# A hybrid recurrent decoder trunk: HGRN2 gate preprocessing in half-sequence slices

## The chip, the cores and the metric

The kernel runs on the eight cores of one Trainium2 chip. Every core takes one of the eight prompt sequences (2048 tokens) and 16 of the 128 decode samples, with the same weights; the cores do not exchange anything. The metric is the device time of the slowest core, in microseconds (us).

Each core has five engines, each with its own queue of instructions that it takes in order: TensorE (PE), VectorE (DVE), ScalarE (ACT), GpSimd (POOL) and SyncE (SP). They wait for each other by semaphores.

## The reference

Two layers and a final RMSNorm. Layer 0 holds an RG-LRU and a Mamba-2 branch, and the change does not touch it. Layer 1 is HGRN2, with 16 heads of 128 x 128 state. What it computes, cut to the core:

```python
def layer_c(h, p, s_c, lb, ...):
    u = rmsnorm(h, norm_w) @ w_in
    q, fx, v, gate = split(u)
    g = logaddexp(log(lb), log1p(-lb) + log_sigmoid(fx))   # log of the forget gate
    k = (1.0 - lb) * sigmoid(-fx)
    o, new_c = hgrn2_scan(q * DK_C ** -0.5, k, v, g, s_c)
    o = o * rsqrt(mean(o * o) + EPS)                        # per head
    h = h + (o * c_norm_w * silu(gate)) @ w_out
    return per_layer_embed(h, p, ple_w, ple_g), new_c

# hgrn2_scan, per head and chunk, with bcum the running sum of g in the chunk:
#   o = (q * exp(bcum)) @ S  +  causal(q, k, exp(bcum_t - bcum_s)) @ v
#   S = exp(b_last) * S + (k * exp(b_last - bcum)).T @ v
```

So per head a running sum of log gates over the tokens gives the factors exp(bcum) for q and exp(-bcum) for k; products of the scaled q and k give the attention inside a chunk; and a state of 128 x 128 goes from chunk to chunk.

## The kernel before, in words

**Tiling.** Features lie on the 128 partitions, tokens on the free axis. The 2048 tokens are taken in two passes of 1024 (`ps_i`); the first pass has the 16 decode samples as columns 1024 to 1039 besides. Layer 1 (`layer1`) takes the 16 heads in four groups of four (`h4`). A group loads four weight blocks, projects v for all its heads (`vtm`), and then runs four generators `head_gen`, one for each head.

**Order of the work.** Nothing schedules at run time: the order in which the program issues instructions is the order on each engine. `run_streams` takes generators in turns, each from one `yield` to the next. At most two are alive (`max_active`), and a new one starts when the last has made `skew` = 1 step, so a pair of heads, A and B, advances with B one step behind A. When A is done the next head starts, and B ends one step later. Two sets of buffers alternate between the heads.

**One head before the change** has these steps:
- three projection steps of 16 matmuls of 512 columns each (f, q, gate), evacuated by ACT: Sigmoid into `sg`, a copy into `qraw`, Silu into `sgate`;
- logarithm of the gate over all columns on ACT into `gg`; on DVE the scaling that makes k out of `sg` (L183 is the helper's line), and the running sum over 1024 columns into `Bc` (L880);
- on DVE two copies of the sums at the middle and the end of the eight chunks of 128 tokens (`sc1`), the subtraction that centres the sums in each chunk (`gg`), and five small operations for the chunks' decay factors (`sc2`);
- on ACT exp of `sc2` into `sce` and of `gg` into `Bc`; on DVE `qt` = q times that;
- on ACT exp of -`gg` into `Bc`; on DVE `kt` = k times that;
- then for each half of four chunks (`HC` = 4): matmuls of `kt` and `qt`, the masking into `c_At` on DVE, transposes of `kt`, copied by ACT into `c_ktm`; matmuls that give the chunks' state terms, copied into `c_kv`; the state chain on DVE, for each chunk a scaled bf16 copy of the state (`c_Sbf`), its decay and the addition of the chunk's term (`Sc`), 12 instructions in all; and the output matmuls, copied by ACT into `gg`;
- the samples (first pass only), and two steps for the head norm, its factor and the gate.

Semaphores are taken per buffer, not per part of one: a write to some columns of `gg`, `Bc`, `qt` or `kt` is ordered against all readers of the buffer. ACT needs a function table for each kind of function. A load (ACT_TABLE_LOAD) is put in by the compiler where the kind changes; Ln and Exp follow each other without one in the trace.

## Time and profile before

| | |
|---|---|
| median of 3 runs | 3318.55 us (3316.22 to 3409.28) |
| the profiled execution, its own time | 3313.19 us |
| span on its cores | 3300.0 to 3311.8 us |
| PE, DVE, ACT busy (share of the span) | 56%, 48%, 43% |
| heads in all | 2 passes x 16, in 16 pairs |

The page is that of the slowest core as the profiler chose it; the views by time and by group are those of core 1, whose span is 3311.8 us. Times in them are microseconds from the span's start. Busy shares are averages over stages of different kinds, so a single pair of heads is read in order of time.

### The profile page before, as it was taken

The page shows a single profiled execution, that of the slowest core. Times are in us where ns is not written, and L with a number is a line of the kernel's source. Part 1 is how long each engine was busy: PE and PEld are TensorE (multiplying, and loading weights), DVE is VectorE, ACT ScalarE, POOL GpSimd, SP SyncE. Part 2 cuts the span into 40 slices and gives each one's busy share as a digit, 9 for nine tenths or more (in the row PEclk, how much of TensorE's full clock was granted, in tenths as well). Part 3 has the DMA queues.
Part 4 walks back from the last instruction along what each step waited for, and adds up shares of the span by engine and source line. Part 5 has one row for each costly group of instructions (what it writes and reads, how often), then busy time and mean ns, then how long its engine had stood idle before and what let it go on. Part 6 is the DMA issues. An engine that isn't in the chain of part 4 may idle for free.

```text
span 3311.0 us, 34338 instructions; the slowest of 8 cores (3300.0 to 3311.8 us)
## 1 busy us (share of the span) xinstructions
PE 1864.4 (56%) x10054; PEld 926.5 (28%) x10054; DVE 1578.9 (48%) x2897; ACT 1438.2 (43%) x2444; POOL 77.6 (2%) x97
## 2 busy tenths in 40 slices
PE   3557655315754545646437554756568554846574
PEld 2223333212322222323223321323233222322232
DVE  1554555455455355453563345353543546364644
ACT  1353444442455553355552345344433544354422
POOL 1000000000000000000000000000000000000000
PEclk9778767557766765767558677867678776867687
DMA  6006101244414233242122400611033122221202
GB/s 122 0 1 89 26 14 26 51 134 106 73 26 82 59 72 74 34 89 64 51 58 45 128 1 1 99 16 26 7 51 51 12 40 39 39 34 18 33 13 73
DMA packets 188092, 163.60 MB, mean 49 GB/s; under 512 B 9043, under 2 KB 178271, under 8 KB 187590
## 3 DMA queue, kind: packets, MB, share of 16 engines
q0 software_dynamic: 87408, 84.97, 18.2%
q1 hardware_dynamic: 100502, 76.44, 8.0%
q8 instruction: 85, 1.39, 0.2%
q14 instruction: 97, 0.79, 0.1%
HBM read 210.89 MB, written 35.80 MB: 75 GB/s over the span
## 4 chain that ended last, share of the span: by engine, by line
PE 43%; DVE 27%; ACT 15%; issue 10%; DMA 4%; DVEq 1%; ACTq 0%; SPq 0%; POOL 0%; POOLq 0%
PE pb L189 40%; PE pb L192 3%; ACT L169 3%; DVE Sc L186 2%; DVE c_Sbf L182 2%; DVE Sc L182 2%; DVE c_B L880 1%; DVE c_g L178 1%; DMA xin<-xp 1%; DVE xnT L186 1%; DVE Wt L178 1%; DVE yy L178 1%; DVEq L58 1%; ACT c_B L169 1%; DVE xdt L178 1%
## 5 line engine op out<-in xcount | busy, mean ns | idle before, releaser
L189 PE MATMUL pb<-xnT,wb 128*128 128x512 bf16 (+1 forms) x3680 | 728.8, 351 | 50.3 <-ACT xnT L172 18.8
L189 PEld LDWEIGHTS pb<-xnT,wb 128*128 128x128 bf16 x3680 | 320.1, 100 | 453.1 <-issue 133.5
L169 ACT ACT_TABLE_LOAD x193 | 247.6, 1283 | 384.2 <-PE pb L189 277.6
L189 PE MATMUL pb<-mixT,wb 128*128 128x512 bf16 (+1 forms) x1280 | 251.5, 357 | 40.4 <-DVE mixT L178 33.2
L189 PE MATMUL pb<-wb,xnT 128*128 128x512 bf16 (+1 forms) x816 | 230.6, 443 | 19.5 <-DVE xnT L186 19.5
L183 DVE TENSOR_SCALAR c_sg<-c_sg,dv 128x1040 f32<-128x1040 f32 (+1 forms) x32 | 26.1, 817 | 357.4 <-ACT c_g L169 357.4
L189 PE MATMUL pb<-c_qt,c_kt 128*128 128x128 bf16 x256 | 39.0, 306 | 254.9 <-ACT c_B L169 199.5
L178 DVE TENSOR_TENSOR hT<-hT,pb 128x512 f32<-128x512 f32 x160 | 93.5, 585 | 148.4 <-PE pb L189 144.0
L189 PEld LDWEIGHTS pb<-mixT,wb 128*128 128x128 bf16 x1280 | 111.3, 101 | 181.0 <-issue 72.9
L189 PEld LDWEIGHTS pb<-wb,xnT 128*128 128x128 bf16 (+1 forms) x816 | 89.2, 110 | 154.1 <-issue 89.1
L189 PE MATMUL pb<-c_qt,c_Sbf 128*128 128x128 bf16 x256 | 68.3, 282 | 110.9 <-DVE c_Sbf L182 110.9
L169 ACT ACTIVATE c_sg<-pb 128x512 f32<-128x512 f32 x160 | 82.3, 514 | 72.1 <-PE pb L189 65.0
L172 ACT CAST vtm<-pb 128x512 bf16<-128x512 f32 x64 | 37.4, 585 | 161.1 <-PE pb L189 161.1
L172 ACT COPY c_g<-pb 128x512 f32<-128x512 f32 x64 | 37.5, 585 | 160.6 <-PE pb L189 160.6
L186 DVE SCALAR_TENSOR_TENSOR Sc<-c_kv,c_sce,Sc 128x128 f32<-128x128 f32 x256 | 90.0, 351 | 27.2 <-DVE Sc L182 0.2
L189 PE MATMUL pb<-ax,dgA 128*128 128x512 bf16 x128 | 41.5, 482 | 103.7 <-DVE tailA L175 62.7
L189 PEld LDWEIGHTS pb<-c_qt,c_kt 128*128 128x128 bf16 x256 | 25.4, 135 | 263.0 <-issue 263.0
L178 DVE TENSOR_TENSOR plesg<-plesg,pb 128x512 f32<-128x512 f32 (+1 forms) x80 | 46.7, 584 | 93.6 <-PE pb L189 90.9
L169 ACT ACTIVATE c_B<-c_g 128x1024 f32<-128x1024 f32 x64 | 67.2, 1049 | 47.5 <-DVE c_sc L175 47.4
L182 DVE TENSOR_SCALAR Sc<-Sc,c_sce 128x128 f32<-128x128 f32 x256 | 73.4, 287 | 28.6 <-DVE c_Sbf L182 1.4
L192 PE MATMUL pb<-identB,ynb 128*128 128x128 bf16 x128 | 17.7, 288 | 119.6 <-DVE ynb L182 113.8
L169 ACT ACTIVATE plesg<-pb 128x512 f32<-128x512 f32 (+1 forms) x80 | 41.1, 514 | 96.9 <-PE pb L189 70.7
(256 smaller groups left out, 3440.7 us busy)
## 6 DMA issues: line engine op xcount, KB each, us to landing
wb<-c_w_in POOLq DMA_DIRECT2D x32, 1024.0 KB, 12.8
wb<-ab_w_in POOLq DMA_DIRECT2D x22, 1024.0 KB, 13.8
xin<-xp SPq DMA_DIRECT2D x4, 2048.0 KB, 9.9
wb<-ab_w_out POOLq DMA_DIRECT2D x8, 1024.0 KB, 10.6
wb<-ple_gate POOLq DMA_DIRECT2D x8, 1024.0 KB, 10.2
bss<-s_S SPq DMA_DIRECT2D x8, 1024.0 KB, 5.1
hs_S0a<-sc SPq DMA_DIRECT2D x16, 512.0 KB
hs_S0b<-sc SPq DMA_DIRECT2D x16, 512.0 KB, 7.4
```

What stands on the lines that cost most here:

```text
L58: self.eng[e].wait_ge(h, v)
L169: return C.op("act", lambda: S_.activation(out=out, in_=in_, func=func, **kw), R, W)
L172: return C.op("act", lambda: S_.copy(out=out, in_=in_), R, W)
L178: return C.op("dve", lambda: V.tensor_tensor(out=out, in0=in0, in1=in1, op=op), R, W)
L182: return C.op("dve", lambda: V.tensor_scalar(out=out, in0=in0, scalar1=s1, scalar2=None, op0=op0), R, W)
L183: return C.op("dve", lambda: V.tensor_scalar(out=out, in0=in0, scalar1=s1, scalar2=s2, op0=op0, op1=op1), R, W)
L186: return C.op("dve", lambda: V.scalar_tensor_tensor(out=out, in0=in0, scalar=scalar, in1=in1, op0=op0, op1=op1), R, W)
L189: return C.op("pe", lambda: nc.tensor.matmul(out, lhsT=lhsT, rhs=rhs, start=start, stop=stop), R, W, inc=True)
L192: return C.op("pe", lambda: nc.tensor.transpose(out, in_, ident), R, W, inc=True)
L880: C.op("dve", lambda: V.tensor_tensor_scan(out=Bc.ap[:, 0:TH], data0=onesF.ap[:, 0:1].to_broadcast([128, TH]), data1=gg.ap[:, 0:TH], initi ...
```

## The change

The preparation of the gates (logarithm, scaling, running sum, centring, decay factors, the two exponentials, `qt` and `kt`), which was done once per head over 1024 columns ahead of the two halves, is put into the loop over the halves and done there on 512 columns. The second half's running sum starts from the last sum of the first half (`sc1`). The columns of the samples get their own logarithm and scaling. The exponential of the decay factors is three instructions of four columns in each half instead of one of 24 columns, and is issued one step earlier than before. The number of steps of a head goes up by four.

```diff
--- before.py
+++ after.py
@@ -875,32 +875,46 @@
                         act(sgate.ap[:, t0:t0 + tn], pb[:, 0:tn], AF.Silu, [pbb], [sgate.b])
                     proj_fm(wg[0], wg[1], fc, xnT.ap, xnT.b, ncols, ev_g)
                     yield
-                    act(gg.ap[:, 0:n], sg.ap[:, 0:n], AF.Ln, [sg.b, dv.b], [gg.b], scale=omc, bias=lbc)
-                    ts(sg.ap[:, 0:n], sg.ap[:, 0:n], nomc, omc, ALU.mult, ALU.add, [sg.b, dv.b], [sg.b])
-                    C.op("dve", lambda: V.tensor_tensor_scan(out=Bc.ap[:, 0:TH], data0=onesF.ap[:, 0:1].to_broadcast([128, TH]),
-                                                             data1=gg.ap[:, 0:TH], initial=0.0, op0=ALU.mult, op1=ALU.add),
-                         [cbuf, gg.b], [Bc.b])
-                    yield
-                    B3 = Bc.ap[:, 0:TH].rearrange("p (j t) -> p j t", t=128)
-                    vcopy(sc1.ap[:, 0:8], B3[:, :, 63], [Bc.b], [sc1.b])
-                    vcopy(sc1.ap[:, 8:16], B3[:, :, 127], [Bc.b], [sc1.b])
-                    tt(gg.ap[:, 0:TH].rearrange("p (j t) -> p j t", t=128), B3, sc1.ap[:, 0:8].unsqueeze(2).to_broadcast([128, NCH, 128]),
-                       ALU.subtract, [Bc.b, sc1.b], [gg.b])
-                    vcopy(sc2.ap[:, 0:1], sc1.ap[:, 0:1], [sc1.b], [sc2.b])
-                    tt(sc2.ap[:, 1:8], sc1.ap[:, 1:8], sc1.ap[:, 8:15], ALU.subtract, [sc1.b], [sc2.b])
-                    vcopy(sc2.ap[:, 8:9], sc1.ap[:, 8:9], [sc1.b], [sc2.b])
-                    tt(sc2.ap[:, 9:16], sc1.ap[:, 9:16], sc1.ap[:, 8:15], ALU.subtract, [sc1.b], [sc2.b])
-                    tt(sc2.ap[:, 16:24], sc1.ap[:, 8:16], sc1.ap[:, 0:8], ALU.subtract, [sc1.b], [sc2.b])
-                    yield
-                    act(sce.ap[:], sc2.ap[:], AF.Exp, [sc2.b], [sce.b])
-                    act(Bc.ap[:, 0:TH], gg.ap[:, 0:TH], AF.Exp, [gg.b], [Bc.b])
-                    stt(qt.ap[:, 0:TH], qraw.ap[:, 0:TH], qscale, Bc.ap[:, 0:TH], ALU.mult, ALU.mult, [qraw.b, Bc.b], [qt.b])
-                    yield
-                    act(Bc.ap[:, 0:TH], gg.ap[:, 0:TH], AF.Exp, [gg.b, qt.b], [Bc.b], scale=-1.0)
-                    tt(kt.ap[:, 0:TH], sg.ap[:, 0:TH], Bc.ap[:, 0:TH], ALU.mult, [sg.b, Bc.b], [kt.b])
-                    yield
+                    HW = HC * 128
+                    if has_s:
+                        sl_ = slice(TH, TH + NS)
+                        act(gg.ap[:, sl_], sg.ap[:, sl_], AF.Ln, [sg.b, dv.b], [gg.b], scale=omc, bias=lbc)
+                        ts(sg.ap[:, sl_], sg.ap[:, sl_], nomc, omc, ALU.mult, ALU.add, [sg.b, dv.b], [sg.b])
                     for hf in range(NCH // HC):
-                        c0 = hf * HC * 128
+                        c0 = hf * HW
+                        cw = slice(c0, c0 + HW)
+                        j0 = hf * HC
+                        act(gg.ap[:, cw], sg.ap[:, cw], AF.Ln, [sg.b, dv.b], [gg.b], scale=omc, bias=lbc)
+                        ts(sg.ap[:, cw], sg.ap[:, cw], nomc, omc, ALU.mult, ALU.add, [sg.b, dv.b], [sg.b])
+                        init = 0.0 if hf == 0 else sc1.ap[:, 8 + j0 - 1:8 + j0]
+                        C.op("dve", lambda: V.tensor_tensor_scan(out=Bc.ap[:, cw], data0=onesF.ap[:, 0:1].to_broadcast([128, HW]),
+                                                                 data1=gg.ap[:, cw], initial=init, op0=ALU.mult, op1=ALU.add),
+                             [cbuf, gg.b, sc1.b], [Bc.b])
+                        yield
+                        B3 = Bc.ap[:, cw].rearrange("p (j t) -> p j t", t=128)
+                        vcopy(sc1.ap[:, j0:j0 + HC], B3[:, :, 63], [Bc.b], [sc1.b])
+                        vcopy(sc1.ap[:, 8 + j0:8 + j0 + HC], B3[:, :, 127], [Bc.b], [sc1.b])
+                        tt(gg.ap[:, cw].rearrange("p (j t) -> p j t", t=128), B3, sc1.ap[:, j0:j0 + HC].unsqueeze(2).to_broadcast([128, HC, 128]),
+                           ALU.subtract, [Bc.b, sc1.b], [gg.b])
+                        if hf == 0:
+                            vcopy(sc2.ap[:, 0:1], sc1.ap[:, 0:1], [sc1.b], [sc2.b])
+                            tt(sc2.ap[:, 1:HC], sc1.ap[:, 1:HC], sc1.ap[:, 8:8 + HC - 1], ALU.subtract, [sc1.b], [sc2.b])
+                            vcopy(sc2.ap[:, 8:9], sc1.ap[:, 8:9], [sc1.b], [sc2.b])
+                            tt(sc2.ap[:, 9:8 + HC], sc1.ap[:, 9:8 + HC], sc1.ap[:, 8:8 + HC - 1], ALU.subtract, [sc1.b], [sc2.b])
+                        else:
+                            tt(sc2.ap[:, j0:j0 + HC], sc1.ap[:, j0:j0 + HC], sc1.ap[:, 7 + j0:7 + j0 + HC], ALU.subtract, [sc1.b], [sc2.b])
+                            tt(sc2.ap[:, 8 + j0:8 + j0 + HC], sc1.ap[:, 8 + j0:8 + j0 + HC], sc1.ap[:, 7 + j0:7 + j0 + HC], ALU.subtract,
+                               [sc1.b], [sc2.b])
+                        tt(sc2.ap[:, 16 + j0:16 + j0 + HC], sc1.ap[:, 8 + j0:8 + j0 + HC], sc1.ap[:, j0:j0 + HC], ALU.subtract, [sc1.b], [sc2.b])
+                        for r0 in (0, 8, 16):
+                            act(sce.ap[:, r0 + j0:r0 + j0 + HC], sc2.ap[:, r0 + j0:r0 + j0 + HC], AF.Exp, [sc2.b], [sce.b])
+                        yield
+                        act(Bc.ap[:, cw], gg.ap[:, cw], AF.Exp, [gg.b], [Bc.b])
+                        stt(qt.ap[:, cw], qraw.ap[:, cw], qscale, Bc.ap[:, cw], ALU.mult, ALU.mult, [qraw.b, Bc.b], [qt.b])
+                        yield
+                        act(Bc.ap[:, cw], gg.ap[:, cw], AF.Exp, [gg.b, qt.b], [Bc.b], scale=-1.0)
+                        tt(kt.ap[:, cw], sg.ap[:, cw], Bc.ap[:, cw], ALU.mult, [sg.b, Bc.b], [kt.b])
+                        yield
                         pa, pab = bank()
                         for jj in range(HC):
                             cs = slice(c0 + jj * 128, c0 + (jj + 1) * 128)
```

On ACT, in a pair of heads of the second pass, from the end of the projections to the first half's matmuls. `c_sg` to `c_g` is the logarithm, `c_sce` the exponential of the decay factors (`c_sc_279` is head A's set, `c_sc_294` head B's), `c_B` from `c_g` an exponential. Before:

```order
L172 CAST c_qraw<-pb 128x512 x2
L169 ACTIVATE c_g<-c_sg,dv 128x1024
L169 ACTIVATE c_sgate<-pb 128x512 x2
L169 ACTIVATE c_g<-c_sg,dv 128x1024
L169 ACTIVATE c_sce<-c_sc_279 128x24
L169 ACTIVATE c_B<-c_g 128x1024 x2
L169 ACTIVATE c_sce<-c_sc_294 128x24
L169 ACTIVATE c_B<-c_g 128x1024
L172 COPY c_ktm<-pb 128x512
L169 ACTIVATE c_B<-c_g 128x1024
```

and with the change:

```order
L172 CAST c_qraw<-pb 128x512 x2
L169 ACTIVATE c_g<-c_sg,dv 128x512
L169 ACTIVATE c_sgate<-pb 128x512 x2
L169 ACTIVATE c_sce<-c_sc_279 128x4 x3
L169 ACTIVATE c_g<-c_sg,dv 128x512
L169 ACTIVATE c_B<-c_g 128x512
L169 ACTIVATE c_sce<-c_sc_294 128x4 x3
L169 ACTIVATE c_B<-c_g 128x512 x2
L172 COPY c_ktm<-pb 128x512
L169 ACTIVATE c_B<-c_g 128x512
```

The three `c_sce` instructions of A now stand ahead of B's logarithm, and B's ahead of A's second exponential. Behind the first half's output copies the same sequence of logarithm, `c_sce` and exponentials comes once more, for the second half.

On DVE, in the same pair, between the state chains of the first half (`c_Sbf`, `Sc`) and those of the second. Before:

```order
L182 TENSOR_SCALAR c_Sbf<-Sc,c_sce 128x128
L182 TENSOR_SCALAR Sc<-Sc,c_sce 128x128
L186 SCALAR_TENSOR_TENSOR Sc<-c_kv,c_sce,Sc 128x128
L178 TENSOR_TENSOR c_At<-pb,mle 128x512 x2
L182 TENSOR_SCALAR c_Sbf<-Sc,c_sce 128x128
```

and with the change:

```order
L186 SCALAR_TENSOR_TENSOR Sc<-c_kv,c_sce,Sc 128x128
L183 TENSOR_SCALAR c_sg<-c_sg,dv 128x512
L890 SCALAR_TENSOR_TENSOR c_B<-onesF,c_sc,c_g 128x512
L175 COPY c_sc<-c_B 128x4 x2
L178 TENSOR_TENSOR c_g<-c_B,c_sc 128x512
L178 TENSOR_TENSOR c_sc_279<-c_sc 128x4 x3
L183 TENSOR_SCALAR c_sg<-c_sg,dv 128x512
L890 SCALAR_TENSOR_TENSOR c_B<-onesF,c_sc,c_g 128x512
L186 SCALAR_TENSOR_TENSOR c_qt<-c_qraw,c_B 128x512
L175 COPY c_sc<-c_B 128x4 x2
L178 TENSOR_TENSOR c_g<-c_B,c_sc 128x512
L178 TENSOR_TENSOR c_sc_294<-c_sc 128x4 x3
```

Two `c_At` multiplications stood between the chains of B's first and A's second half. Now the scaling, the running sum (here L890), the copies, the centring and three small operations of A and of B stand there, followed by `kt`, `qt` and `c_At` of both.

## Rows read from the trace of the kernel before

**Rows 1.** The page, its first part: busy us, share of the span, instructions.

```profile
PE 1864.4 (56%) x10054; PEld 926.5 (28%) x10054; DVE 1578.9 (48%) x2897; ACT 1438.2 (43%) x2444; POOL 77.6 (2%) x97
```

**Rows 2.** PE in order of time: start, us, engine, line, operation [idle before <-releaser].

```profile
2554.33 20.88 PE L189 MATMUL pb<-xnT,wb 128*128 128x512 bf16 x96
2589.49 0.59 PE L189 MATMUL pb<-c_qt,c_kt 128*128 128x128 bf16 x4 [14.28 <-ACT c_B L169]
...
2618.58 21.67 PE L189 MATMUL pb<-xnT,wb 128*128 128x512 bf16 x90
```

**Rows 3.** Windows: length; PE, PEld, DVE, ACT, POOL busy; clock, DMA share, GB/s.

```profile
2575.10:2594.90 19.80, 2.72 (x21) 1.90 (x20) 16.38 (x26) 10.58 (x14) 0.00 (x0) 0.58 0.00 0
2594.90:2615.50 20.60, 9.43 (x62) 5.75 (x62) 15.85 (x51) 7.62 (x13) 0.00 (x0) 0.50 0.00 0
```

**Rows 4.** DVE in order of time, the same pair of heads.

```profile
2575.15 0.81 DVE L183 TENSOR_SCALAR c_sg<-c_sg,dv 128x1024 f32<-128x1024 f32 x1 [35.44 <-ACT c_g L169]
...
2578.27 0.45 DVE L175 COPY c_sc<-c_B 128x8 f32<-128x8 f32 x2
2578.82 1.22 DVE L178 TENSOR_TENSOR c_g<-c_B,c_sc 128x1024 f32<-128x1024 f32 x1
...
2580.21 0.17 DVE L178 TENSOR_TENSOR c_sc<-c_sc 128x7 f32<-128x7 f32 x1
2580.48 0.15 DVE L175 COPY c_sc<-c_sc 128x1 f32<-128x1 f32 x1
2580.74 0.44 DVE L178 TENSOR_TENSOR c_sc<-c_sc 128x7 f32<-128x7 f32 x2
2581.12 0.81 DVE L183 TENSOR_SCALAR c_sg<-c_sg,dv 128x1024 f32<-128x1024 f32 x1
...
2588.01 1.23 DVE L178 TENSOR_TENSOR c_kt<-c_sg,c_B 128x1024 bf16<-128x1024 f32 x1
...
2592.24 1.23 DVE L178 TENSOR_TENSOR c_kt<-c_sg,c_B 128x1024 bf16<-128x1024 f32 x1 [0.97 <-ACT c_B L169]
...
2594.91 0.28 DVE L182 TENSOR_SCALAR c_Sbf<-Sc,c_sce 128x128 bf16<-128x128 f32 x1
...
2604.62 1.31 DVE L178 TENSOR_TENSOR c_At<-pb,mle 128x512 bf16<-128x512 f32 x2
2605.84 0.28 DVE L182 TENSOR_SCALAR c_Sbf<-Sc,c_sce 128x128 bf16<-128x128 f32 x1
```

**Rows 5.** Groups by line and shape: count, busy us, mean ns, idle before.

```profile
L169 ACT ACT_TABLE_LOAD x193 | 247.6, 1283 | 385.3 <-PE pb L189 277.2 <-DVE dtt L178 66.5 <-DVE vt L175 22.4
...
L880 DVE TENSOR_TENSOR_SCAN c_B<-onesF,c_g 128x1024 f32<-128x1024 f32 x32 | 73.1, 2284 | 0.0
...
L178 DVE TENSOR_TENSOR c_At<-pb,mle 128x512 bf16<-128x512 f32 x64 | 43.1, 688 | 13.5 <-PE pb L192 13.4
...
L178 DVE TENSOR_TENSOR c_g<-c_B,c_sc 128x1024 f32<-128x1024 f32 x32 | 39.2, 1225 | 3.3
```

**Rows 6.** ACT in order of time, the same pair.

```profile
2573.80 1.24 ACT L169 ACTIVATE c_g<-c_sg,dv 128x1024 f32<-128x1024 f32 x1
...
2576.36 1.29 ACT L169 ACTIVATE c_sgate<-pb 128x512 bf16<-128x512 f32 x2
2577.66 1.28 ACT L169 ACT_TABLE_LOAD   x1
...
2581.27 0.22 ACT L169 ACTIVATE c_sce<-c_sc 128x24 f32<-128x24 f32 x1 [1.07 <-DVE c_sc L178]
2581.40 1.04 ACT L169 ACTIVATE c_B<-c_g 128x1024 f32<-128x1024 f32 x1
```

**Rows 7.** ACT in order of time, start of the program.

```profile
22.40 1.28 ACT L169 ACT_TABLE_LOAD   x1 [22.40 <-DVE vt L175]
23.69 0.21 ACT L169 ACTIVATE dv<-vt 128x8 f32<-128x8 f32 x1
23.99 0.21 ACT L169 ACTIVATE dv<-dv 128x8 f32<-128x8 f32 x1
```

## The prediction

> **What bounds the kernel now.** No engine is busy throughout: PE shows 56% of the span, DVE 48%, ACT 43% [rows 1]. So the stage that is changed has to be read by itself. I first looked at the windows of one pair of heads of the second pass, then at the rows of PE, DVE and ACT in it, in order of time.
>
> On PE the pair has three parts [rows 2]: 96 projection matmuls end at 2575.2, PE then sits idle for 14.28 us until the first matmul on qt and kt at 2589.49, and the next pair's projections start at 2618.58. The reader should see that the 43 us between 2575.2 and 2618.6 belong to DVE and ACT. In the two windows of this stretch DVE is busy 16.38 of 19.80 us and 15.85 of 20.60, while PE has 2.72 and 9.43 and a granted clock of 0.58 and 0.50, the latter its lower level of 1.2 GHz [rows 3]. What DVE leaves free in the second window, 4.75 us over 51 instructions, are gaps of about 0.1 us between instructions that depend on each other. DVE takes its instructions in order and cannot put anything in there.
>
> DVE's order in the pair, heads A and B [rows 4]: A's preparation from 2575.15; B's from 2581.12; the multiplications that give kt at 2588.01 and 2592.24; then the state chains of the first half, four chunks of A from 2594.91 and four of B, ended by 2604.62; two c_At multiplications; and from 2605.84 the state chains of the second half. Waits for ACT within the preparation are short (0.97 us before B's kt). Two state chains of one half take 2604.62 - 2594.91 = 9.7 us.
>
> **The change, part by part.** Nothing is removed in kind. Each head's logarithm, scan, subtraction, exponentials and two multiplications are cut in halves, and the second half's are issued behind the first half's output copy. The order on DVE puts A's and B's second-half preparation behind *both* first-half state chains, in the place where two c_At multiplications stood. It is not issued among matmuls of the other head that could fill PE: the two streams are one step apart, so both prepare at the same time. I price one pair of the second pass.
>
> *Lengths.* A DVE multiplication of 512 columns takes 0.688 us and a subtraction of 1024 takes 1.225 [rows 5], so an instruction has about 0.15 us that do not shrink, and half of an operation of length d costs (d + 0.15)/2: scan 2.284 to 1.22, the scaling of sg 0.81 to 0.48, qt, kt and the subtraction to 0.69. On ACT, 24 columns take 0.22 and 1024 take 1.04 [rows 6], so 512 columns fewer save 0.42: the exponential goes to 0.63, the logarithm (1.24) to 0.82. From A's scaling to its subtraction there are 3.67 us now (2575.15 to 2578.82, [rows 4]); with the halves of scaling and scan 2.28, of which the two copies are 0.55 (2578.27 to 2578.82). From the subtraction to the end of the last small operation there are 2.36 (2578.82 to 2581.18); this becomes 1.82 in the first half, and 1.27 in the second, which has two small operations fewer at 0.27 each (2580.21 to 2580.48).
>
> *First half.* A's logarithm ends 0.42 earlier, at 2574.62, and DVE starts at 2574.72 (0.1 us to hand over, as now). A's small factors are ready 4.10 later, at 2578.82. Now ACT's order matters. Before, B's logarithm came ahead of A's factors c_sce and was done at 2580.2 (2577.66, a load of 1.28 and 1.24), while DVE was still busy with A [rows 6]. In the change c_sce of A stands ahead of B's logarithm, and there are three of them. They wait for DVE, and the table load, which in these rows always stands right before the first function of the other kind, moves with them: load 2578.9 to 2580.2 (1.28 us), three c_sce 0.73 (0.22 each, 0.08 between, the last overlapped by its successor as now: 2581.27 to 2581.40), B's logarithm until 2581.75. DVE starts B at 2581.85, later than the 2581.12 of before, with 3.0 us idle in front. Scaling and scan 1.7, qt of A 0.6, copies 0.55, subtraction and small ones 1.82: 2586.5. ACT then needs 0.1 + 0.73 for B's c_sce, which now stands ahead of A's second exponential, and 0.63 for that one; kt of A ends at 2588.7 instead of 2589.24. From there to the first state chain were 5.67 us; a shorter exponential and a shorter kt take 0.42 + 0.54 off. The chain starts at 2593.4: a gain of 1.5 us against 2594.91.
>
> *Second half.* The two state chains last the same 9.7 us, to 2603.1. A's logarithm on ACT is done long before that, beside B's state chain, so this one part is hidden. From 2603.1: A to its factors 3.55; c_sce and B's logarithm 0.1 + 0.73 + 0.82 (DVE idle 1.7); B 0.1 + 1.7 + 0.6 + 0.55 + 1.27; c_sce and exponential 0.1 + 0.73 + 0.63 (idle again); kt 0.8; and 4.7 to the state chain as in the first half. That is 16.4: 2619.5 where it is 2605.84 now. **13.6 us per pair** are lost, and everything behind it (two chains, the norm, the next projections) shifts with it. What is idle meanwhile is PE, in two stretches per pair instead of one.
>
> *All pairs.* 32 scans [rows 5] are 16 pairs: 16 x 13.6 = 218 us. The eight pairs of the first pass issue a separate 16-column logarithm for the samples, once per head; by the 0.22 us of c_sce about 0.4 per pair, 3 us in all. Weight loads and state loads get more time and cost nothing; the DMAs are the same ones. Sum against the profiled execution: 3313.2 + 221 = 3534. That execution lies 5.4 under the median of the three runs, so I forecast **3539 us**, 6.6% slower.
>
> *Both ends of what the trace does not show.* Small c_sce: 0.13 apart if they overlap fully (as c_sce and its successor do now) or 0.4 apart if the hand-over inside ACT takes twice as long; four groups per pair on the path, -1.4 to +0.8 us. A half scan: at least 1.14 (half, -0.3 per pair), at most 1.29 with a fixed part twice as large (+0.3). The table load: as it now stands behind a wait, 0; if it ran ahead of it, -1.28 per pair. Together 10.6 to 14.7 us per pair, 3491 to 3557.
>
> **Table loads, row and rule.** In the row at 2577.66 the load is 1.28 us and starts the moment the Silu before it ends; the logarithm follows at its end [rows 6]. The Trainium skill, "ScalarE: Activation LUTs", section "What ACT_TABLE_LOAD costs", puts a switch of sets at about 2.66 us, a drain of 1380 ns added to the load of 1283; no row shows the drain here, and by that figure the now exposed load would add an estimated 16 x 1.38 = 22 us more.
>
> **Rivals.**
> 1. *One more table load per pair.* After the Silu, the first function is now Exp (c_sce) rather than Ln. If the set loaded for Exp lacks Ln, B's logarithm needs another load of 1.28 us, right in DVE's idle time: 16 x 1.28 = 20 us, 3559. Against it: near the start one load stands before an Exp, and the Ln after it has none [rows 7]. (The same page of the Trainium skill, "ScalarE: Activation LUTs", section "Table sets: the hidden batching unit", lists a set with exp that holds no ln, and one with both; the trace shows the second one in use.) Chance 0.08.
> 2. *Only the added DVE work counts.* If ACT's replies came in time everywhere, the price would be the fixed part of five split operations per head, 5 x 0.15, and five more small ones at 0.27: 2.1 per head, 4.2 per pair, 67 us: 3386, on the border of 2%. For it: in the trace DVE waits little. Against it: it does so because B's long operations cover A's replies, and these are halved while c_sce moves ahead of them. Chance 0.06.
> 3. *The second half is hidden*, as the words of the change suggest: it runs under matmuls and state chains of the first half, and only the 1.5 us per pair by which the first half starts earlier count: 16 x 1.5 = 24 us less, 3295, not slower. It decides if DVE can take the second-half scan before 2603, that is between the state chains. Against it: its place in DVE's order is behind both chains, and DVE is the engine that both need. Chance 0.04.
>
> **How the numbers follow.** The forecast has 0.82. About 2% (66 us) is what a measurement of this kernel tells from no change. The range 3490 to 3580 takes the bounds of the forecast and rival 1 with some of the same bounds above it; left out are rivals 2 and 3 and what misses the bounds, under 2 in 10. Slower by over 2%: the forecast, rival 1 and half of rival 2, 0.93. Within 2%: the rest of rival 2 and most of rival 3, 0.06. Faster by over 2%: 0.01, out of rival 3, which would have to give three times its sum.
>
> **What would show it.** On PE the 14.28 us before the first qt/kt matmul shrink by about 0.5 to 1, and a second idle stretch of about 12 us appears between the halves. On DVE, B's scaling waits for ACT's c_g about 3 us in the first half and 1.7 in the second, and A's kt about 1.5 in each; scans are 64 of about 1.2 us. On ACT the load after the second Silu waits for DVE, and there are 193 loads as before [rows 5]. The pair's period goes from 64.3 to about 78 us. I would be wrong if second-half scans start before the second state chain ends, if scans of 512 columns are not near 1.2 us, or if loads number 209.

## The result, and the profile after

The changed kernel takes 3547.66 us (median of 10 runs; before: 3315.19 of 10). The ratio is 1.069, with a 95% interval of 1.066 to 1.072: **slower by 6.9%**. Forecast were 3539 us. Its profiled execution took 3544.61 us. In some executions of either kernel the cores of one die run at a lower clock and take longer, so medians can lie high and kernels are compared below by their profiled or fastest executions and by ratios that leave the disturbed ones out.

PE in a pair of heads of the second pass, changed kernel, the same view as [rows 2]:

```profile
2677.64 20.88 PE L189 MATMUL pb<-xnT,wb 128*128 128x512 bf16 x96
2712.15 0.58 PE L189 MATMUL pb<-c_qt,c_kt 128*128 128x128 bf16 x4 [13.63 <-DVE c_kt L178]
...
2738.36 0.58 PE L189 MATMUL pb<-c_qt,c_kt 128*128 128x128 bf16 x4 [12.52 <-DVE c_kt L178]
...
2755.57 22.45 PE L189 MATMUL pb<-xnT,wb 128*128 128x512 bf16 x96
```

The period of a pair is 2755.57 - 2677.64 = 77.93 us, where it was 64.25. There are now two stretches in which PE waits for the first matmul on qt and kt: 13.63 us (before 14.28) and a new one of 12.52 between the halves. What ends both is DVE's kt.

The windows of these two stretches, columns as in [rows 3]:

```profile
2698.50:2717.00 18.50, 2.63 (x21) 1.89 (x20) 10.44 (x28) 8.98 (x18) 0.00 (x0) 0.56 0.00 0
...
2726.50:2743.00 16.50, 2.61 (x20) 1.90 (x20) 9.98 (x23) 5.59 (x15) 0.00 (x0) 0.50 0.00 0
```

DVE is busy 10.44 of 18.50 us and 9.98 of 16.50. Before, in the one stretch, it was 16.38 of 19.80 [rows 3]. So the half preparations are short of DVE work, and yet they take almost as long as the whole one took. PE's granted clock is 0.56 and 0.50 of full speed in both, as before.

DVE in order of time in this pair, the rows that answer to [rows 4]:

```profile
2698.03 0.55 DVE L183 TENSOR_SCALAR c_sg<-c_sg,dv 128x512 f32<-128x512 f32 x1 [34.01 <-ACT c_g L169]
2698.50 1.22 DVE L890 TENSOR_TENSOR_SCAN c_B<-onesF,c_g 128x512 f32<-128x512 f32 x1
...
2705.16 0.55 DVE L183 TENSOR_SCALAR c_sg<-c_sg,dv 128x512 f32<-128x512 f32 x1 [2.98 <-ACT c_g L169]
...
2711.21 0.69 DVE L178 TENSOR_TENSOR c_kt<-c_sg,c_B 128x512 bf16<-128x512 f32 x1 [1.51 <-ACT c_B L169]
...
2716.61 0.28 DVE L182 TENSOR_SCALAR c_Sbf<-Sc,c_sce 128x128 bf16<-128x128 f32 x1
...
2726.19 0.54 DVE L183 TENSOR_SCALAR c_sg<-c_sg,dv 128x512 f32<-128x512 f32 x1
2726.65 1.28 DVE L890 TENSOR_TENSOR_SCAN c_B<-onesF,c_sc,c_g 128x512 f32<-128x512 f32 x1
...
2731.93 0.55 DVE L183 TENSOR_SCALAR c_sg<-c_sg,dv 128x512 f32<-128x512 f32 x1 [1.70 <-ACT c_g L169]
...
2737.52 0.69 DVE L178 TENSOR_TENSOR c_kt<-c_sg,c_B 128x512 bf16<-128x512 f32 x1 [1.51 <-ACT c_B L169]
...
2742.82 0.28 DVE L182 TENSOR_SCALAR c_Sbf<-Sc,c_sce 128x128 bf16<-128x128 f32 x1
```

B's scaling (2705.16) waits 2.98 us for ACT's c_g in the first half and 1.70 (2731.93) in the second, where before it waited for nothing [rows 4]; A's kt waits 1.51 in each half. From A's scaling to its first state chain it is 2698.03 to 2716.61, 18.6 us (before 19.8); from the end of the two chains, where the second half's scaling stands at 2726.19, to the next chain at 2742.82 it is 16.6 us (before 1.2, the two c_At).

ACT in the same pair, answering to [rows 6]:

```profile
2699.24 1.29 ACT L169 ACTIVATE c_sgate<-pb 128x512 bf16<-128x512 f32 x2
2702.26 1.28 ACT L169 ACT_TABLE_LOAD   x1 [1.73 <-DVE c_sc L178]
2703.55 0.80 ACT L169 ACTIVATE c_sce<-c_sc 128x4 f32<-128x4 f32 x3
2704.25 0.80 ACT L169 ACTIVATE c_g<-c_sg,dv 128x512 f32<-128x512 f32 x1
```

The load of 1.28 us stands 1.73 us behind the Silu, since it waits with c_sce for DVE; then come three c_sce, and B's logarithm only at 2704.25.

The page of the changed kernel, fifth part, for all pairs (columns as in [rows 5]):

```profile
L169 ACT ACT_TABLE_LOAD x193 | 247.6, 1283 | 407.8 <-PE pb L189 273.3
L189 PE MATMUL pb<-c_qt,c_kt 128*128 128x128 bf16 x256 | 37.4, 300 | 451.9 <-DVE c_kt L178 451.9
...
L169 ACT ACTIVATE c_sce<-c_sc 128x4 f32<-128x4 f32 x192 | 39.4, 205 | 196.4 <-DVE c_sc L178 184.5
```

Loads are 193, as before [rows 5]. The matmuls on qt and kt, one group for each head and half, waited 451.9 us in all for kt.

### The profile page after: what moved, and what is told of

The parts are those of the page before. It is cut to its first block, busy times and chain, and to the rows that moved or that the text cites. A ratio compares the mean times of both kernels' runs of the same rounds, so it can differ in the third digit from the quotient of the medians.

```text
span 3543.5 us, 35363 instructions; the slowest of 8 cores (3532.9 to 3543.5 us)
## 1 busy us (share of the span) xinstructions
PE 1869.3 (53%) x10054; PEld 922.1 (26%) x10054; DVE 1633.0 (46%) x3233; ACT 1493.6 (42%) x2716; POOL 77.6 (2%) x97
## 4 chain that ended last, share of the span: by engine, by line
PE 40%; DVE 27%; ACT 17%; issue 10%; DMA 4%; DVEq 1%; ACTq 0%; SPq 0%; POOL 0%; POOLq 0%
PE pb L189 37%; ACT L169 3%; PE pb L192 3%; DVE Sc L186 2%; DVE Sc L182 2%; DVE c_Sbf L182 2%; DVE c_B L890 1%; DVE c_kt L178 1%; DVE c_g L178 1%; ACT c_g L169 1%; ACT c_sce L169 1%; ACT c_B L169 1%; DVE c_sg L183 1%; DVEq L58 1%; DMA xin<-xp 1%
## 5 line engine op out<-in xcount | busy, mean ns | idle before, releaser
L189 PE MATMUL pb<-c_qt,c_kt 128*128 128x128 bf16 x256 | 37.4, 300 | 451.9 <-DVE c_kt L178 451.9
L183 DVE TENSOR_SCALAR c_sg<-c_sg,dv 128x512 f32<-128x512 f32 (+1 forms) x80 | 39.6, 495 | 433.5 <-ACT c_g L169 433.5
L169 ACT ACTIVATE c_sce<-c_sc 128x4 f32<-128x4 f32 x192 | 39.4, 205 | 196.4 <-DVE c_sc L178 184.5
L182 DVE TENSOR_SCALAR c_Sbf<-Sc,c_sce 128x128 bf16<-128x128 f32 x256 | 72.9, 285 | 21.4 <-DVE Sc L186 0.9
L169 ACT ACTIVATE plesg<-pb 128x512 f32<-128x512 f32 (+1 forms) x80 | 41.2, 515 | 97.5 <-PE pb L189 71.2
```

The source lines that it names most:

```text
L169: return C.op("act", lambda: S_.activation(out=out, in_=in_, func=func, **kw), R, W)
L182: return C.op("dve", lambda: V.tensor_scalar(out=out, in0=in0, scalar1=s1, scalar2=None, op0=op0), R, W)
L183: return C.op("dve", lambda: V.tensor_scalar(out=out, in0=in0, scalar1=s1, scalar2=s2, op0=op0, op1=op1), R, W)
L189: return C.op("pe", lambda: nc.tensor.matmul(out, lhsT=lhsT, rhs=rhs, start=start, stop=stop), R, W, inc=True)
```

## The experiments

**The order on ACT, undone in the changed kernel.** Three runs: one strided exponential for a half's decay factors instead of three, in the same place; the three moved one step later; and both.

```diff
-                        for r0 in (0, 8, 16):
-                            act(sce.ap[:, r0 + j0:r0 + j0 + HC], sc2.ap[:, r0 + j0:r0 + j0 + HC], AF.Exp, [sc2.b], [sce.b])
+                        act(sce.ap[:].rearrange("p (r j) -> p r j", r=3)[:, :, j0:j0 + HC],
+                            sc2.ap[:].rearrange("p (r j) -> p r j", r=3)[:, :, j0:j0 + HC], AF.Exp, [sc2.b], [sce.b])
                         yield
```

> The changed kernel, with the decay factors' exponential of a half as one strided instruction instead of three, in the same place. Theory (DVE waits for ACT's replies, and ACT's small instructions stand in front of them): four groups per pair of heads on the path, each 0.7 us shorter by about 0.6, 2.4 us per pair, 16 pairs: 38 us less, about 3509 us, ratio to the kernel before 1.058; DVE's wait before B's scaling goes from 2.98 to about 2.4 us. Rival (only the instructions added on DVE count): nothing, 3547, since no DVE instruction is removed.

Measured: 3511.62 us (median), ratio 1.061 (1.058 to 1.063); the fastest execution is 33 us under that of the changed kernel, of 38 expected. On DVE in its trace, B's scaling and A's kt in the first half:

```profile
2684.71 0.55 DVE L183 TENSOR_SCALAR c_sg<-c_sg,dv 128x512 f32<-128x512 f32 x1 [2.40 <-ACT c_g L169]
...
2690.17 0.69 DVE L178 TENSOR_TENSOR c_kt<-c_sg,c_B 128x512 bf16<-128x512 f32 x1 [0.93 <-ACT c_B L169]
```

The waits are 2.40 and 0.93 us instead of 2.98 and 1.51: ACT's three small instructions were on the path, 0.6 us each time. No DVE instruction had been taken away, so the rival falls.

```diff
-                        for r0 in (0, 8, 16):
-                            act(sce.ap[:, r0 + j0:r0 + j0 + HC], sc2.ap[:, r0 + j0:r0 + j0 + HC], AF.Exp, [sc2.b], [sce.b])
                         yield
+                        for r0 in (0, 8, 16):
+                            act(sce.ap[:, r0 + j0:r0 + j0 + HC], sc2.ap[:, r0 + j0:r0 + j0 + HC], AF.Exp, [sc2.b], [sce.b])
                         act(Bc.ap[:, cw], gg.ap[:, cw], AF.Exp, [gg.b], [Bc.b])
```

> The changed kernel, with the three exponentials of the decay factors one step later, beside the first exponential as in the kernel before, so that B's logarithm goes ahead of them on ACT. Theory: DVE's 2.98 us before B's scaling in the first half shrink to about 0.6, the 1.7 us in the second half go away, and A's second exponential no longer stands behind B's factors: 4.1 us in the first half and 3.4 in the second, 7.5 per pair, 119 us less, about 3428 us, ratio 1.034. Rival (only the added DVE instructions count): 3547, the DVE instructions are the same ones. If the second half's place behind both state chains were all, and the order on ACT nothing, also 3547.

Measured: 3432.24 us in the profiled execution and the lowest of four, ratio 1.041 (1.033 to 1.049): 111 us less than the changed kernel, of 119 expected. **About half of the loss is the place of c_sce on ACT**, and nothing in DVE's order was changed for it.

> Both edits: one exponential for the decay factors of a half, one step later. Theory: its three small instructions are then mostly beside DVE's work, so little more than the later place alone gives: 3410 to 3428 us, ratio 1.029 to 1.034. What is then left over the kernel before, some 100 us, would be the fixed part of the split DVE instructions (67 us as worked out in the prediction) and exposed replies of the second half. Rival (the effects add up): 119 + 38 less, 3390, ratio 1.023.

Measured: 3433.82 us, ratio 1.036 (1.034 to 1.038). The fastest executions, 3432.87 and 3432.24, are the same as with the later place alone; the 33 us of the first run are inside the 111, as the theory said, and the two do not add up. DVE in a pair of this kernel:

```profile
2641.23 0.55 DVE L183 TENSOR_SCALAR c_sg<-c_sg,dv 128x512 f32<-128x512 f32 x1 [34.01 <-ACT c_g L169]
...
2645.95 0.55 DVE L183 TENSOR_SCALAR c_sg<-c_sg,dv 128x512 f32<-128x512 f32 x1 [0.58 <-ACT c_sce L169]
...
2650.43 0.69 DVE L178 TENSOR_TENSOR c_kt<-c_sg,c_B 128x512 bf16<-128x512 f32 x1
...
2655.83 0.28 DVE L182 TENSOR_SCALAR c_Sbf<-Sc,c_sce 128x128 bf16<-128x128 f32 x1
...
2665.41 0.54 DVE L183 TENSOR_SCALAR c_sg<-c_sg,dv 128x512 f32<-128x512 f32 x1
...
2669.40 0.55 DVE L183 TENSOR_SCALAR c_sg<-c_sg,dv 128x512 f32<-128x512 f32 x1
...
2678.72 0.28 DVE L182 TENSOR_SCALAR c_Sbf<-Sc,c_sce 128x128 bf16<-128x128 f32 x1
```

B's scaling waits 0.58 us and then not at all (2669.40), kt of A has no wait. From A's scaling to its first chain it is 14.6 us now, and 13.3 in the second half.

**The same order, put alone into the kernel before.** Whole sequences; the only edit is that the one exponential of 24 columns is issued a step earlier.

```diff
                     tt(sc2.ap[:, 16:24], sc1.ap[:, 8:16], sc1.ap[:, 0:8], ALU.subtract, [sc1.b], [sc2.b])
+                    act(sce.ap[:], sc2.ap[:], AF.Exp, [sc2.b], [sce.b])
                     yield
-                    act(sce.ap[:], sc2.ap[:], AF.Exp, [sc2.b], [sce.b])
```

> The kernel before, whole sequences, with only the one exponential of the decay factors (24 columns) moved one step earlier, to where the change has it. Theory: the table load and B's logarithm now wait for A's factors (2581.2 in the trace of before), B's scaling starts at about 2584.0 instead of 2581.1, and A's second exponential stands behind B's factors: 4.3 us per pair, 69 us in all, 3384 us, ratio 1.021. Rival (only split instructions cost): no change, 3315.

Measured: 3385.18 us, ratio 1.021 (1.019 to 1.023), 70 us more than before: about 2%, and clear of no change. DVE, first and second scaling and A's kt:

```profile
2606.42 0.81 DVE L183 TENSOR_SCALAR c_sg<-c_sg,dv 128x1024 f32<-128x1024 f32 x1 [35.59 <-ACT c_g L169]
...
2615.28 0.81 DVE L183 TENSOR_SCALAR c_sg<-c_sg,dv 128x1024 f32<-128x1024 f32 x1 [2.83 <-ACT c_g L169]
...
2623.59 1.23 DVE L178 TENSOR_TENSOR c_kt<-c_sg,c_B 128x1024 bf16<-128x1024 f32 x1 [1.36 <-ACT c_B L169]
```

B's scaling stands 8.86 us behind A's, where it was 5.97 [rows 4], and waits 2.83; kt of A stands 17.2 us behind A's scaling instead of 12.9. 16 times these 4.3 us per pair are 69 us, the whole loss. So one small instruction of ACT, moved past another one, costs 2% with no slice in the program.

**The samples' 16 columns.** On top of both edits the samples' logarithm and scaling are taken with the second half instead of by instructions of their own.

```diff
-                    if has_s:
-                        sl_ = slice(TH, TH + NS)
-                        act(gg.ap[:, sl_], sg.ap[:, sl_], AF.Ln, [sg.b, dv.b], [gg.b], scale=omc, bias=lbc)
-                        ts(sg.ap[:, sl_], sg.ap[:, sl_], nomc, omc, ALU.mult, ALU.add, [sg.b, dv.b], [sg.b])
...
-                        act(gg.ap[:, cw], sg.ap[:, cw], AF.Ln, [sg.b, dv.b], [gg.b], scale=omc, bias=lbc)
-                        ts(sg.ap[:, cw], sg.ap[:, cw], nomc, omc, ALU.mult, ALU.add, [sg.b, dv.b], [sg.b])
+                        cx = slice(c0, c0 + HW if hf == 0 else n)
+                        act(gg.ap[:, cx], sg.ap[:, cx], AF.Ln, [sg.b, dv.b], [gg.b], scale=omc, bias=lbc)
+                        ts(sg.ap[:, cx], sg.ap[:, cx], nomc, omc, ALU.mult, ALU.add, [sg.b, dv.b], [sg.b])
```

> As the run with both edits (one exponential for the decay factors, one step later), and the samples' 16 columns are taken with the second half's logarithm and scaling instead of by instructions of their own in front of the first half. Theory: semaphores are taken per buffer, so in the first pass the first half's logarithm waits for DVE's scaling of the 16 sample columns (0.55 us of idle time on ACT, 0.95 us in all, for each head); both heads' delays are on the path: 1.9 us per pair, 8 pairs, 15 us less than that run, about 3418 us. Rival (the prediction's price of 0.4 us per pair): 3 us less, 3431, not to be told from no change.

Measured: 3420.16 us in the profiled execution (lowest 3419.91), 13 us less than the fastest without the edit (3432.87). The median of its four runs is 3456.63, and there is no ratio for it. The two kernels ran in different sets of runs, in which the fastest execution of the kernel before was 3315.52 and 3310.70, so the times alone leave some 5 us open. The traces settle where the gain is: from the first to the last pair's start of A's scaling, the first pass takes 774.3 us with the edit and 785.5 without it (seven pairs), the second pass, which has no samples, 579.0 and 578.2. In the changed kernel's first pass, ACT showed the cause:

```profile
933.80 0.40 ACT L169 ACTIVATE c_g<-c_sg,dv 128x16 f32<-128x16 f32 x1
934.75 0.81 ACT L169 ACTIVATE c_g<-c_sg,dv 128x512 f32<-128x512 f32 x1 [0.55 <-DVE c_sg L183]
```

The logarithm of 512 columns stands 0.55 us behind that of 16, waiting for DVE: the scaling of the sample columns writes sg, and the wait is for the buffer. With the edit it starts at the load's end:

```profile
934.11 1.28 ACT L169 ACT_TABLE_LOAD   x1
935.40 0.81 ACT L169 ACTIVATE c_g<-c_sg,dv 128x512 f32<-128x512 f32 x1
```

**The slices kept, their place undone.** Both halves are prepared ahead of the first half's matmuls.

```diff
                         tt(kt.ap[:, cw], sg.ap[:, cw], Bc.ap[:, cw], ALU.mult, [sg.b, Bc.b], [kt.b])
                         yield
+                    for hf in range(NCH // HC):
+                        c0 = hf * HW
                         pa, pab = bank()
```

> As the run with the samples' columns in the second half (profiled at 3420 us), but both halves are prepared ahead of the first half's matmuls: the slices stay, their place between the halves is undone. Theory (two parts are left over the kernel before: the added DVE instructions, 4.2 us per pair, and one more hand-over from preparation to state chain): the second half's exit (from A's kt to its first state chain 4.7 us, of which 1.3 are DVE work that stays) goes away, the two c_At multiplications (1.2) return between the chains: some 2 to 3 us per pair less, 3370 to 3390 us, ratio 1.017 to 1.023; what remains is the price of splitting alone, near the 67 us of the prediction. Rival (the place behind the state chains is the whole of what is left): back to 3315.

Measured: 3384.03 us the lowest, 3386.18 in the profile, ratio 1.020 (1.016 to 1.025): 36 us less than with the place kept. PE in a pair:

```profile
2586.27 20.88 PE L189 MATMUL pb<-xnT,wb 128*128 128x512 bf16 x96
2626.76 0.58 PE L189 MATMUL pb<-c_qt,c_kt 128*128 128x128 bf16 x4 [19.62 <-ACT c_B L169]
...
2635.46 0.63 PE L189 MATMUL pb<-c_qt,c_kt 128*128 128x128 bf16 x4
...
2655.40 22.24 PE L189 MATMUL pb<-xnT,wb 128*128 128x512 bf16 x96
```

One idle stretch again, of 19.62 us, against 14.28 with whole sequences; nothing waits for kt between the halves. The 72 us that remain over the kernel before (lowest run 3312.17; 67 by the ratio, whose interval holds 2%) are what splitting costs with order, samples and place undone. The prediction had put the fixed part of the DVE instructions at 67, but the 72 are not that part alone. DVE has 320 instructions more and is busy 46 us longer (1625.2, against 1578.9 [rows 1]); the rest are gaps and waits, such as 0.58 us for ACT before B's first scaling in each pair. What it is worth without those waits was not measured.

**Does it need more distance between the two heads?** The preparation could lie beside the other head's projections if the heads were not one step apart. Three runs change only that number: 3 and 8 in the kernel before, 8 in the changed one.

```diff
-SKEW_H = int(_os.environ.get("K_SKEW_H", "1"))
+SKEW_H = int(_os.environ.get("K_SKEW_H", "3"))
```

> The kernel before, whole sequences, but the second head of a pair starts three steps behind the first instead of one, so that its projections are issued beside the first head's preparation. Theory (PE is idle 14.3 us per pair because both heads prepare at the same time): the 10.4 us of B's projections go into A's preparation, less about 1 us of slower hand-over: 8 to 10 us per pair, 130 to 160 less, 3155 to 3185 us. Rival (ACT's order takes it back: B's Sigmoid and Silu stand among A's Ln and Exp, with two to four more table loads of 1.28 us per pair on the path): 4 to 7 us per pair, 3205 to 3250. Rival 2 (the stage is bound by DVE's work alone): no change, 3315.

Measured: 3388.64 us, ratio 1.022 (1.020 to 1.024): **slower by about 2%, against the theory and both rivals**, none of which had a loss. PE's part did come true: in a pair the first matmul on qt and kt comes 29.2 us after the start of the projections, where it was 35.2 [rows 2]. But on ACT:

```profile
2577.89 1.28 ACT L169 ACT_TABLE_LOAD   x1
...
2584.09 1.28 ACT L169 ACT_TABLE_LOAD   x1 [2.06 <-DVE c_sc L178]
...
2586.57 1.28 ACT L169 ACT_TABLE_LOAD   x1
...
2589.17 1.28 ACT L169 ACT_TABLE_LOAD   x1
```

and on DVE, where A's scaling, qt and kt and the factor of A's head norm are:

```profile
2577.98 0.81 DVE L183 TENSOR_SCALAR c_sg<-c_sg,dv 128x1024 f32<-128x1024 f32 x1 [27.69 <-ACT c_g L169]
...
2586.66 1.23 DVE L186 SCALAR_TENSOR_TENSOR c_qt<-c_qraw,c_B 128x1024 bf16<-128x1024 bf16 x1 [2.65 <-ACT c_B L169]
2591.62 1.23 DVE L178 TENSOR_TENSOR c_kt<-c_sg,c_B 128x1024 bf16<-128x1024 f32 x1 [3.73 <-ACT c_B L169]
...
2626.07 1.28 DVE L186 SCALAR_TENSOR_TENSOR c_g<-c_g,vt,c_sg 128x1024 f32<-128x1024 f32 x1 [4.96 <-ACT c_sg L169]
```

The last of them in the kernel before:

```profile
2616.79 1.28 DVE L186 SCALAR_TENSOR_TENSOR c_g<-c_g,vt,c_sg 128x1024 f32<-128x1024 f32 x1 [1.30 <-ACT c_sg L169]
```

B's Sigmoid and Silu now stand among A's Ln and Exp. Four loads of 1.28 us stand between 2577.89 and 2590.45, and A's qt and kt wait 2.65 and 3.73 us for ACT; loads are 233 instead of 193. A's preparation takes 15.1 us to its first matmul. After it, the chains of A and B no longer stand back to back: B's preparation is between A's kt and A's first chain. The pair is 71.9 us long, 7.7 over before. At its end A's head norm waits 4.96 us for ACT instead of 1.30, and B's last state chain stands behind it in DVE's order (2628.60). The waits of DVE in front of these instructions, over all heads, account for the loss: before qt they go from 4.9 to 64.3 us, before kt from 14.1 to 61.9, before the head norm's factor from 41.2 to 164.9, while those before the scalings fall from 358.7 to 198.6. That is 71 us more, and the fastest executions are 70 apart (3385.22 and 3315.52); the head norm is the largest part. The loss is in the second pass: from the first to the last pair's start of A's scaling it takes 589 us, before 534, and the first pass 731, before 727. How much of it belongs to the loads was not separated.

> The kernel before with the second head eight steps behind the first: B's projections beside A's matmul and state steps, and heads overlap across the pairs of a group. Theory: in the steady state a pair takes some 45 us instead of 64, but in each group of four heads the first head's preparation and the last head's end stand alone (some 20 us): 16 us less per group, 16 groups of four heads in 2 passes would be 8: 130 us less, 3185 us. Rival (DVE bound): no change. More table loads than 193.

Measured: 3492.81 us the lowest, ratio 1.058 (1.045 to 1.072); again a miss. There are 209 loads. On core 5, DVE's masking, which needs PE's products of qt and kt, waits 176.3 us in all, where it waited 13.5 [rows 5]:

```profile
L178 DVE TENSOR_TENSOR c_At<-pb,mle 128x512 bf16<-128x512 f32 x64 | 44.2, 690 | 176.3 <-PE pb L192 175.1
```

PE takes its instructions in order too, and now the other head's projections stand in front of these products: a row of 16 runs from 2703.61, the products follow at 2708.37, and DVE's masking starts at 2708.86 after 4.61 us of idle time. The waits before the addition of the chunks' terms grow as well, from 27.2 to 95.2 us, behind the next 16 projections. These two sum to 231 us more, against a loss of 177; other waits got shorter. So with this distance DVE, whose queue sets the length of the stage, stands idle for PE.

The projections themselves are a small part. Two stretches of core 5 in which PE does 16 of them, columns as in [rows 3]:

```profile
2703.60:2708.40 4.80, 4.80 (x18) 1.94 (x19) 0.55 (x2) 1.98 (x3) 0.00 (x0) 0.73 0.00 0
2708.80:2712.30 3.50, 3.50 (x21) 1.61 (x19) 1.17 (x3) 1.75 (x4) 0.00 (x0) 1.00 0.02 5
```

In the first, behind a stretch in which PE was mostly idle, the granted clock is 0.73 on average, between its two levels (1.2 and 2.4 GHz), and the 16 take 4.8 us; in the second it is 1.00 and they take 3.5, as in the kernel before, where 96 took 20.88 [rows 2]. All 2944 matmuls of this form in the program together take 741 us on this core, 26 more than before.

> The changed kernel with the second head eight steps behind the first. This gives the half slices what the words of the change say: matmul work of the other head beside a half's preparation. Theory (the slices cost because both heads prepare at the same time): the loss against the kernel before mostly disappears, about 52 us per pair plus 26 per group of four heads, near 3330 us; but still slower than the whole sequences at the same distance, by the 67 us of split instructions or more. Rival (the halves' fixed costs are on the path whatever stands beside them): 3548 less what the kernel before gains from the same distance.

Measured: 3645.25 us, ratio 1.101 (1.095 to 1.108), 4.3% over the whole sequences at the same distance (lowest runs, 3644.34 and 3492.81). So the slices lose 152 us there instead of 232. Which of their waits are covered was not traced. That more distance would bring the changed kernel near 3330 is refuted.

**Taking work off DVE instead.** If DVE's queue sets the pair's length, shortening that queue should pay fully. In the kernel before, ACT scales the chunk's term while it copies it, and DVE updates the state in one instruction instead of two.

```diff
-                        acopy(kvA.ap[:], pS[:, 0:HC * 128].rearrange("p (j t) -> p j t", t=128), [pSb], [kvA.b])
+                        for jj in range(HC):
+                            j = hf * HC + jj
+                            act(kvA.ap[:, jj, :], pS[:, jj * 128:(jj + 1) * 128], AF.Copy, [pSb, sce.b], [kvA.b[jj]], scale=sce.ap[:, 16 + j:17 + j])
...
-                            ts(Sc.ap[:, h, :], Sc.ap[:, h, :], sce.ap[:, 8 + j:9 + j], None, ALU.mult, None, [Sc.b[h], sce.b], [Sc.b[h]])
-                            stt(Sc.ap[:, h, :], kvA.ap[:, jj, :], sce.ap[:, 16 + j:17 + j], Sc.ap[:, h, :], ALU.mult, ALU.add,
-                                [kvA.b, sce.b, Sc.b[h]], [Sc.b[h]])
+                            stt(Sc.ap[:, h, :], Sc.ap[:, h, :], sce.ap[:, 8 + j:9 + j], kvA.ap[:, jj, :], ALU.mult, ALU.add,
+                                [kvA.b[jj], sce.b, Sc.b[h]], [Sc.b[h]])
```

> The kernel before, whole sequences, with the state chain one DVE instruction shorter per chunk: ACT scales the chunk's term while it copies it out of PSUM (four copies of 128 columns with a scale instead of one of 512), and DVE decays the state and adds the term in one instruction. Theory (DVE's queue sets the pair's length): 16 chunks per pair lose 0.39 us each (start to start, 2595.30 to 2595.70), 6.3 us; ACT's four copies take about 0.6 us longer, now and then in front of a chain: 4.8 to 6.3 us per pair, 77 to 100 less, 3215 to 3240 us, ratio 0.970 to 0.977. Rival (the latency through PE and ACT bounds the stage, not DVE): under 20 us.

Measured: ratio 0.975 (0.970 to 0.979), lowest run 3231.57 us: **faster by 2.5%**, 80 us, at the lower end of what was expected. PE in a pair:

```profile
2513.02 20.88 PE L189 MATMUL pb<-xnT,wb 128*128 128x512 bf16 x94
2548.18 0.59 PE L189 MATMUL pb<-c_qt,c_kt 128*128 128x128 bf16 x4 [14.27 <-ACT c_B L169]
...
2572.30 22.14 PE L189 MATMUL pb<-xnT,wb 128*128 128x512 bf16 x94
```

The stretch before the first qt/kt matmul is 14.27 us as before; the period is 59.3 us instead of 64.25. The groups by line and shape:

```profile
L186 DVE SCALAR_TENSOR_TENSOR Sc<-Sc,c_sce,c_kv 128x128 f32<-128x128 f32 x256 | 90.1, 352 | 28.4 <-DVE c_Sbf L182 1.2 <-ACT c_kv L169 0.7
...
L169 ACT ACTIVATE c_kv<-pb,c_sce 128x128 f32<-128x128 f32 x256 | 73.0, 370 | 28.5 <-PE pb L189 28.4
```

ACT's four copies per half cost 73.0 us where the one had cost 37.4, and it hardly shows: DVE's update of the state waited 0.7 us for them in all. The rival, under 20 us, falls.

```diff
-                    vcopy(sc2.ap[:, 0:1], sc1.ap[:, 0:1], [sc1.b], [sc2.b])
-                    tt(sc2.ap[:, 1:8], sc1.ap[:, 1:8], sc1.ap[:, 8:15], ALU.subtract, [sc1.b], [sc2.b])
-                    vcopy(sc2.ap[:, 8:9], sc1.ap[:, 8:9], [sc1.b], [sc2.b])
-                    tt(sc2.ap[:, 9:16], sc1.ap[:, 9:16], sc1.ap[:, 8:15], ALU.subtract, [sc1.b], [sc2.b])
+                    tt(sc2.ap[:, 0:16].rearrange("p (r j) -> p r j", r=2), sc1.ap[:].rearrange("p (r j) -> p r j", r=2)[:, :, 0:8],
+                       sc1.ap[:, 8:16].unsqueeze(1).to_broadcast([128, 2, 8]), ALU.subtract, [sc1.b], [sc2.b])
```

> The same with the five small operations for the decay factors as two: sc1 gets a column of zeros ahead of the chunks' last sums, and the two differences with the previous sum are one subtraction. Theory: three small DVE instructions less per head at 0.25 us, 1.5 us per pair, 24 us less than the run with the fused chain: 3190 to 3216 us, ratio 0.963 to 0.970. Rival (B's and A's small operations lie beside ACT's work): no further change.

Measured: ratio 0.970 (0.965 to 0.976), lowest run 3209.98 us, which is 22 us under the lowest with the fused chain alone. The two intervals overlap, so the step between them is likely and not shown; that this version beats both kernels is.

## Why the prediction was right

The time lay in the range and the mechanism was the one named. The increase forecast was 221 us, and the fastest executions are 232 apart. That the forecast of 3539 lies within 9 us of the measured median is in part luck: 5.4 us of it came from laying the sum on a median of three runs rather than on the profiled execution. By its steps:

- *The place of the second half.* Forecast were 16.4 us between the chains of the two halves, measured 16.6 (2726.19 to 2742.82). Rival 3, that it is hidden, falls: the second-half scan starts at 2726.65, behind both chains. Inside the 16.6 is a wait of 0.46 us in front of A's centring (2728.93) that the forecast did not have and that I cannot explain; other pieces were as much shorter. Keeping the slices and undoing the place gives back 36 us.
- *The order on ACT.* Forecast were waits of 3.0 and 1.7 us before B's scaling and of 1.5 before A's kt; measured 2.98, 1.70 and 1.51. The period is 77.93 us against 77.9. This was the largest part: moving c_sce back gives 111 us, and putting it forward in the kernel before costs 70.
- *The added DVE work* (rival 2, 67 us) is real as a part and wrong as the whole: 72 us remain when place, order and samples are undone, and DVE's busy time over the whole program grew by 54 us (1633.0, against 1578.9 [rows 1]) of the 232.
- *The samples* were the term that was mis-sized: 3 us in all by the price of one small ACT instruction, where removing them gave 13. That is ten of the 11 us by which the sum was short. The step overlooked is that the scaling on DVE writes the buffer that the next logarithm reads, so ACT waits for DVE in front of the first half of each head.
- *Table loads.* 193, so rival 1 falls. The load moved behind the wait, as taken; it is 1.28 us, and the first c_sce starts at its end (2702.26 and 2703.55). By the Trainium skill, "ScalarE: Activation LUTs", section "What ACT_TABLE_LOAD costs", a drain of 1380 ns would come with it, an estimated 22 us over all pairs; the rows show none.

Taken one after the other, the parts are: order on ACT 111, samples 13, place 36, splitting 72; together the 232 us between the fastest executions (3543.66 and 3311.49). They sum to that because each run starts from the one before it, and they depend on the order in which they are undone; the three small c_sce, 33 alone, are inside the first.

What I expected in the experiments beyond the forecast, that more distance between the heads would fill the idle stretches of PE and so shorten the kernel, was wrong in all three runs; with whole sequences DVE waited longer instead.

## What to carry to other kernels

When engines take their work in order, cutting an operation in two costs something by itself (72 us here), and I would expect it to pay only if something else that can run stands between the halves; no run here shows one that pays. Here both heads did the same thing at the same time, and the second half came to stand behind the longest work of the engine it needs. Look at what a moved small instruction stands in front of: c_sce takes 0.2 us, and it cost 111 us by holding the next head's logarithm behind another engine's reply. And ask first which queue sets the length of the stage: one DVE instruction less per chunk gave 80 us, and no rearrangement tried here gave anything over the kernel before.

## What the runs showed of the hardware that was not expected

- On ACT the size of a small operation hardly counts: c_sce of 4 columns takes 205 ns on average, of 24 columns 0.22 us [rows 6]. What counts is how many there are: three in a row took 0.70 us until the next instruction started (2703.55 to 2704.25).
- An initial value taken from a column instead of a constant makes the scan of 512 columns 1.28 us instead of 1.22 (2726.65 and 2698.50).
- A table load stood behind the wait of the function that needed it, so it lengthened a reply rather than using the idle time before it (2702.26, idle 1.73 us before it).
- Sixteen projections in a stretch whose granted clock was 0.73, behind idle time of PE, took 4.8 us, against 3.5 in the next stretch, where it was 1.00.
